# Four joins of a two-layer decoder step: bank release, shared weight buffers, states through eight banks, values in 512 columns

**Trace summary.** One profiled execution on the slowest core, in us unless ns is written; L12 is line 12 of the kernel. 1 busy time (PEld: TensorE's weight loads), 2 busy tenths in 40 slices (PEclk: granted clock), 3 DMA queues, 4 the chain that ended last, 5 costly groups with the idle time before them and its releaser, 6 DMA issues. The chain is left out here.

```text
span 3365.7 us, 47991 instructions
## 1 busy us (share of the span) xinstructions
PE 3049.1 (91%) x19729; PEld 2808.2 (83%) x19729; DVE 1555.0 (46%) x2271; ACT 909.3 (27%) x1419; POOL 144.1 (4%) x100
## 2 busy tenths in 40 slices
PE   5999879799999999997799884699989999999998
PEld 5988757599999999996599774545569999999998
DVE  4199535544323323353699734655233332332332
ACT  3045235432211111123121232365123320110110
POOL 0022100000000000000022000000200000000000
PEclk7999889899999999998699856899889999999999
DMA  4337236221111111112111001131631111111111
GB/s 143 109 101 272 85 120 193 62 88 50 44 44 46 45 46 44 41 40 86 42 44 44 8 15 38 56 135 54 238 125 44 44 44 44 50 41 47 44 46 68
DMA packets 277883, 246.43 MB, mean 73 GB/s; under 512 B 29553, under 2 KB 252754, under 8 KB 275674
## 3 DMA queue, kind: packets, MB, share of 16 engines
q1 hardware_dynamic: 263701, 198.94, 19.4%
q10 hardware_dynamic: 10054, 32.66, 2.8%
q0 software_dynamic: 4000, 13.11, 1.1%
HBM read 216.09 MB, written 62.44 MB: 83 GB/s over the span
## 5 line engine op out<-in xcount | busy, mean ns | idle before, releaser
L235 PE MATMUL ps<-h_given,w_parts_given 128*128 128x352 f32 x6048 | 979.8, 323 | 0.0
L235 PEld LDWEIGHTS ps<-h_given,w_parts_given 128*128 128x128 f32 x6048 | 979.0, 188 | 0.0
L235 PE MATMUL ps<-hidden_ffn,w_parts_given 128*128 128x352 f32 x4176 | 682.3, 325 | 20.9 <-DVE w_parts_given L211 20.9
L235 PEld LDWEIGHTS ps<-hidden_ffn,w_parts_given 128*128 128x128 f32 x4176 | 680.4, 189 | 21.9 <-issue 21.9
L211 DVE TENSOR_TENSOR w_parts_given<-w_given,w_parts_given 128x1024 fp32r<-128x1024 f32 (+2 forms) x154 | 181.9, 1181 | 625.9 <-ACT w_parts_given L207 625.9
L207 ACT ACTIVATE w_parts_given<-w_given 128x1024 fp32r<-128x1024 f32 (+2 forms) x154 | 157.9, 1026 | 911.4 <-PE ps L235 868.6
L1780 DVE TENSOR_TENSOR home<-home,ps 128x1056 f32<-128x1056 f32 (+1 forms) x64 | 80.3, 1254 | 428.8 <-PE ps L235 405.9
L738 DVE SCALAR_TENSOR_TENSOR yT<-uT,taps,yT 128x1024 f32<-128x1024 f32 x120 | 152.7, 1272 | 0.0
L2242 DVE TENSOR_SCALAR_CACHE_REDUCE dv_new<-work,key_value 128x1024 uint8<-128x1024 f32 (+4 forms) x160 | 144.5, 916 | 7.6 <-DMA gvS<-const_chunk_inside 7.6
L235 PE MATMUL ps<-h_given,w_parts_cd 128*128 128x352 f32 x864 | 138.4, 323 | 0.0
L235 PEld LDWEIGHTS ps<-h_given,w_parts_cd 128*128 128x128 f32 x864 | 138.3, 188 | 0.0
(11 more groups left out here) (434 smaller groups left out, 3528.5 us busy)
## 6 DMA issues: line engine op xcount, KB each, us to landing
w_given<-in_w_ffn_gate SPq DMA_DIRECT2D x44, 512.0 KB, 3.8
w_given<-in_w_ffn_up SPq DMA_DIRECT2D x44, 512.0 KB, 3.8
kv_early<-in_cache_dsa_kv SPq DMA_DIRECT2D x60, 256.0 KB, 3.5
w_given<-in_w_ffn_down SPq DMA_DIRECT2D x32, 448.0 KB, 3.5
w_cd<-in_w_in_cd SPq DMA_DIRECT2D x20, 512.0 KB, 3.9
w_qk<-in_w_in_ab SPq DMA_DIRECT2D x18, 512.0 KB, 4.0
x_spill<-home SPq DMA_DIRECT2D x2, 4224.0 KB, 13.6
home<-x_spill SPq DMA_DIRECT2D x2, 4224.0 KB
```

Of the source, the lines that this page charges most:

```text
L235: last = pe.matmul(S.ps[:, j * 1536 + at:j * 1536 + at + size], w[:, k, j, :], x[:, k, t:t + size], start=k == 0 and n == 0, stop=k == kt ...
```

**Starting point.**

| what | value |
|---|---|
| median of 3 runs | 3368.39 us (3367.85 to 3375.69) |
| the profiled execution's time | 3367.38 us |
| its span in the profile | 3365.7 us |
| TensorE matmuls busy | 3049.1 us, 91% |
| VectorE busy | 1555.0 us, 46% |
| ScalarE busy | 909.3 us, 27% |
| GpSimd busy | 144.1 us, 4% |
| TensorE's granted clock, mean | 0.933 of full speed |

**Computes.**

```python
def ab_mix(h, w_in, conv_w, conv_b, ln_g, ln_b, qn, kn, w_out, tab, conv_hist, win_bufs):
    a_lin, a_gate, q, k, v = split_cols(h @ w_in, AB_SPLITS)      # 512, 512, 768, 768, 768 columns
    a_out, conv_st = conv_module(a_lin * jax.nn.sigmoid(a_gate), conv_hist, conv_w, conv_b, ln_g, ln_b)
    q = rmsnorm(q.reshape(shp), qn)
    k = rmsnorm(k.reshape(shp), kn)
    ...
            o, lse = dilated_window_prompt(q[:, :, hs], k[:, :, hs], v[:, :, hs], dil, window, tg)
            st = jnp.stack([k[:, :, hs], v[:, :, hs]], axis=2)[:, -min(window, l_len):]
    ...
    return merged @ w_out, conv_st, win_st

def cd_mix(...):
    cq, ck, cv, c_lr, c_gate, dq, dk, dv, iq, ik, iw = split_cols(h @ w_in, CD_SPLITS)
    ...
    kv_rows = jnp.stack([dk, dv.reshape(dshp)], axis=2)     # dv: 512 columns, the values
    ...
    # the attention then takes exactly topk keys, ties by position
```

**Change tried.** In `entry`, ScalarE's release of the first PSUM bank moves from behind the gain loads to ahead of the input's high parts. `entry` and `qkv_products` share one set of weight buffers, and `entry` loads and splits the first pair of `qkv_products`, on ScalarE and VectorE. The states of layer 0 go through eight PSUM banks, with VectorE and ScalarE copying in turn into places of their own; they are stored with fewer, larger transfers, and the waits for these and the moves of the new rows go into the block of `dilated_prompt`. The values of layer 1 stream 512 columns in one group, from weights that come in four chunks of two `k`; the chunks' arrival buffer is then used by the key counting in place of one of its own.

```diff
             load_weight_pairs(sp, W, KD, CC, w_cols(w, CONV_CH), w_cols(w, 0), there=1)
+            for j in range(2):
+                W.load(sp, j, CC + 1, KD, wk[:, :, 2 * CONV_CH + j * P:2 * CONV_CH + (j + 1) * P])
...
             act.activation(rstd, rstd, ACT.Exp, scale=-0.5).then_inc(rstd_ready, 1)
+            act.sem_inc(W.free[0], 1)
             for k in range(KD):
                 act.wait_ge(normalised, k + 1)
...
-            act.sem_inc(W.free[0], 1)
             for i in range(CC):
-                if i + 1 < CC:
-                    W.high(act, 0, i + 2, KD)
+                W.high(act, 0, i + 2, KD)
                 act.wait_ge(W.product[0], i + 2)
                 act.wait_ge(W.free[1], i + 1)
                 act.activation(by3(gate), slot(S, 0), ACT.Sigmoid).then_inc(W.free[0], 1)
-                if i + 1 < CC:
-                    W.high(act, 1, i + 2, KD)
...
-                if c + 1 < CC:
-                    for j in range(2):
-                        W.low(dve, j, c + 2, KD)
+                for j in range(2):
+                    W.low(dve, j, c + 2, KD)
...
-def qkv_products(nc, S, uT, taps, yT, vS, v_new):
+def qkv_products(nc, S, W, uT, taps, yT, vS, v_new):
...
-        W = Weights(nc, ctx, "qk")
+        BEFORE = CC
...
-            load_weight_pairs(sp, W, KD, QK_PAIRS + V_PAIRS, *w_pairs(w, 2 * CONV_CH))
+            load_weight_pairs(sp, W, KD, QK_PAIRS + V_PAIRS, *w_pairs(w, 2 * CONV_CH), before=BEFORE, there=1)
...
-            multiply_pairs(pe, S, W, KD, 1, S.h)
+            multiply_pairs(pe, S, W, KD, 1, S.h, before=BEFORE)
...
-            for j in range(2):
-                act.sem_inc(W.free[j], 1)
-                W.high(act, j, 1, KD)
...
-            for j in range(2):
-                pool.sem_inc(W.lo_made[j], 1)
-            with pool.Fori(1, QK_PAIRS + V_PAIRS + 1) as n:
+            with pool.Fori(BEFORE + 2, BEFORE + QK_PAIRS + V_PAIRS + 1) as n:
...
+class FirstStates:
+
+
+
+    SLOTS = 8
+
+    def __init__(self, nc, S, uT, vS, v_new, k_rows, v_rows, cached):
+        self.S, self.k_rows, self.v_rows, self.v_new, self.vS = S, k_rows, v_rows, v_new, vS
+        self.turned, self.by_dve, self.by_act = add_sems(nc, "states_turned", "states_by_dve", "states_by_act")
+        self.rows_in, self.stored, self.new_rows = add_sems(nc, "new_rows_in", "states_stored", "new_rows_out")
+        at = lambda first, n: cached.kv[:, first:first + n]
+        qk = lambda f, t: S.qk[:, 6 + f, t * P:(t + 1) * P]
+        last = lambda first: [uT[:, c, first:first + HIST] for c in range(CC)]
+        self.jobs = [(last(U_PROMPT - HIST), HIST, at(0, 512))]
+        self.jobs += [(last(U_PROMPT + n * U_SEQ + L_NEW), HIST, at(512 + n * 512, 512)) for n in range(N_SEQ)]
+        self.jobs += [([S.qk[:, 6 + f, SEQ:T] for f in fs], TS, at(4608 + fs[0] * P, len(fs) * P)) for fs in ((0, 1, 2, 3), (4, 5))]
+        self.jobs += [([qk(0, QT - 1), qk(1, QT - 1)], P, at(5376, 256))]
+        self.jobs += [([qk(2 + f, t) for t in (u, u + 1) for f in range(2)], P, at(5632 + (u - 4) * 256, 512)) for u in (4, 6)]
+        self.jobs += [([qk(4 + f, t) for t in (u, u + 1) for f in range(2)], P, at(6656 + u * 256, 512)) for u in (0, 2, 4, 6)]
+        o, tiles = S.o, lambda first, n: at(first, n * 256).rearrange("p (t x) -> p t x", t=n)
+        keys = [o[name][0, 0].rearrange("(t p) a h d -> p t a (h d)", p=P)[:, :, 0, :] for name in ("win128_p", "win512_p", "win2048_p")]
+        self.stores = [(9, [(o["conv_p"][0, 0], at(0, 512)[0:HIST]),
+                            (o["conv_s"][0].rearrange("n r c -> r n c"), at(512, 4096)[0:HIST].rearrange("r (n c) -> r n c", n=N_SEQ))]),
+                       (12, [(keys[0], tiles(5376, 1))]), (14, [(keys[1], tiles(5632, 4))]), (18, [(keys[2], tiles(6656, 8))])]
+        self.new_keys = (11, k_rows, at(4608, 768)[0:TS])
+
+    def values(self):
+        rows = [self.S.o[name][0, 0].rearrange("t a h d -> t a (h d)") for name in ("win128_p", "win512_p", "win2048_p")]
+        return [(rows[0][:, 1, :], self.vS[:, 0, QT - 1, :]),
+                (rows[1].rearrange("(j r) a x -> j r a x", r=4)[:, :, 1, :], self.vS[:, 1, 1:QT:2, :]),
+                (rows[2].rearrange("(j r) a x -> j r a x", r=8)[:, :, 1, :], self.vS[:, 2, :, :])]
+
+    def tensor(self, pe):
+        for i, (tiles, n, dst) in enumerate(self.jobs):
+            if i >= self.SLOTS:
+                pe.wait_ge(self.by_act if i % 2 else self.by_dve, (i - self.SLOTS) // 2 + 1)
+            for f, tile in enumerate(tiles):
+                last = pe.transpose(self.S.ps[0:n, i % self.SLOTS * BANK + f * P:i % self.SLOTS * BANK + (f + 1) * P], tile, self.S.ident[:, :])
+            last.then_inc(self.turned, 1)
+
+    def turn_of(self, i):
+        tiles, n, dst = self.jobs[i]
+        at = i % self.SLOTS * BANK
+        return dst[0:n], self.S.ps[0:n, at:at + P * len(tiles)]
+
+    def vector(self, dve):
+        for i in range(0, len(self.jobs), 2):
+            dve.wait_ge(self.turned, i + 1)
+            dve.tensor_copy(*self.turn_of(i)).then_inc(self.by_dve, 1)
+
+    def scalar(self, act):
+        for i in range(1, len(self.jobs), 2):
+            act.wait_ge(self.turned, i + 1)
+            act.activation(*self.turn_of(i), ACT.Copy).then_inc(self.by_act, 1)
+        act.dma_start(self.v_rows.rearrange("t (g x) -> t g x", g=3), self.v_new[:, :, :]).then_inc(self.rows_in, 16)
+        act.wait_ge(self.S.v_blocks, 16 * 2 * QT)
+        for dst, src in self.values():
+            act.dma_start(dst, src).then_inc(self.stored, 16)
+
+    def wait_copied(self, sp, jobs):
+        sp.wait_ge(self.by_dve, (jobs + 1) // 2)
+        sp.wait_ge(self.by_act, jobs // 2)
+
+    def sync(self, sp):
+        for jobs, outs in self.stores:
+            self.wait_copied(sp, jobs)
+            for dst, src in outs:
+                sp.dma_start(dst, src).then_inc(self.stored, 16)
+            if jobs == 9:
+                jobs, dst, src = self.new_keys
+                self.wait_copied(sp, jobs)
+                sp.dma_start(dst, src).then_inc(self.rows_in, 16)
+
+    def move_new_rows(self, sp):
+        sp.wait_ge(self.rows_in, 32)
+        for g, name in enumerate(("win128_s", "win512_s", "win2048_s")):
+            out = self.S.o[name][0].rearrange("n t a h d -> n t a (h d)")
+            keep = out.shape[1]
+            for a, rows in ((0, self.k_rows), (1, self.v_rows)):
+                sp.dma_start(out[:, keep - L_NEW:keep, a, :], rows[:, g * GW:(g + 1) * GW].rearrange("(n l) x -> n l x", n=N_SEQ)).then_inc(self.new_rows, 16)
+
+    def wait_stored(self, sp):
+        sp.wait_ge(self.stored, 16 * 8)
+
+    def wait_new_rows(self, sp):
+        sp.wait_ge(self.new_rows, 16 * 6)
+
+
+def layer0_states(nc, S, states, bias_lines):
     with ExitStack() as ctx:
-        (new_rows,) = add_sems(nc, "new_rows_out")
         block = ctx.enter_context(nc.Block())
 
         @block.sync
         def _(sp):
-            count = 0
-            for g, name in enumerate(("win128_s", "win512_s", "win2048_s")):
-                out = o[name][0].rearrange("n t a h d -> n t a (h d)")
-                keep = out.shape[1]
-                for a, rows in ((0, k_rows), (1, v_rows)):
-                    sp.dma_start(out[:, keep - L_NEW:keep, a, :], rows[:, g * GW:(g + 1) * GW].rearrange("(n l) x -> n l x", n=N_SEQ)).then_inc(new_rows, 16)
-                    count += 1
-            sp.wait_ge(new_rows, 16 * count)
+            bias_lines.load(sp)
+            states.sync(sp)
+
+        @block.tensor
+        def _(pe):
+            states.tensor(pe)
+
+        @block.vector
+        def _(dve):
+            states.vector(dve)
+
+        @block.scalar
+        def _(act):
+            states.scalar(act)
 
...
+            states.move_new_rows(sp)
+            states.wait_stored(sp)
...
+            states.wait_new_rows(sp)
...
-        self.keys, self.place = keys, sb("equal_place", [P, 2, S_KEYS])
+        self.keys, self.places = keys, raw[:, :, :, :].rearrange("p m k c -> p (m k c)")
...
+    def place(self, j):
+        n = self.keys.lines[j].shape[1]
+        return self.places[0:self.keys.rows[j], j % 2 * S_KEYS:j % 2 * S_KEYS + n]
...
 def dsa_value_products(nc, S, dvS, dv_new, keys):
 
+    CHUNKS = KD // 2
     with ExitStack() as ctx:
-        W = Weights(nc, ctx, "dv")
-        product, kept = add_sems(nc, "dv_product", "dv_kept")
-        left_out = LeftOut(nc, ctx, keys)
+        raw = ctx.enter_context(nc.sbuf_tensor("w_dv", [P, 2, 2, BANK], F32))
+        parts = Parts(nc, ctx, "w_parts_dv", [KD, BANK])
+        loaded = add_sems(nc, "dv_loaded0", "dv_loaded1")
+        hi_made, lo_made, product, kept = add_sems(nc, "dv_hi_made", "dv_lo_made", "dv_product", "dv_kept")
+        left_out = LeftOut(nc, ctx, keys, raw)
         vps = S.ps[:, 3072:4096].rearrange("p (b c) -> p b c", b=2)
+        w = S.d["w_in_cd"][0].rearrange("(k p) m -> p k m", p=P)[:, :, DV_:DV_ + BANK]
```

(84 more changed lines are left out.)

**Predicted.** The prediction took TensorE as the engine that waits or ends last at each of four joins. Gains of 16 + 6.5 + 14 + 8 = 44.5 us led from 3368.4 to about 3324; it predicted 3325 us, 8 in 10 between 3314 and 3341.

**Outcome.** The kernel now needs 1.1% less time.

The changed kernel took 3335.01 us (median of 4 runs, 3328.88 to 3336.20) against 3372.04 us (4 runs) for the kernel before beside it: a ratio of 0.9885, 95% interval 0.9863 to 0.9907, so 31 to 46 us faster. The profiled execution took 3336.2 us (span 3334.4, granted clock 0.937). TensorE's mean granted clock changes from one execution to the next, and the time with it: of seven further runs of the kernel before, two at 0.932 and 0.934 took 3369.2 and 3366.2 us, five at 0.926 to 0.928 took 3378.3 to 3381.1.

What follows compares the result with a forecast made beforehand.

Steps and rivals of the forecast that it cites:

- First gate product: First projection: unit 0 follows the input's parts piece by piece, the pair ends at 74.4 instead of 91.0; about 16 us gained.
- Join to the query products: Before query and key products: weights already there instead of 11.24 us idle, barrier some 2.4 us later; about 6.5 us gained.
- may cost a little back at its end: VectorE's convolution, after the join to query and key products, starts later against TensorE; possible loss, no size given.
- States: Layer 0 states, 28.6 us: eight banks, two copying engines, no store waited for take some 14 us; about 14 gained.
- Values of layer 1: Layer 1 value products: with chunks the first tile follows the loads, end near 2129 instead of 2137.4; 8 us gained.
- The clock as a way to slower (3399): First pair and value products: trickled starts keep TensorE at its lower clock, adding 25 and about 50 us; slower 0.02.

**Why the prediction was right.**

The forecast was 3325 us with a range of 3314 to 3341, as a sum of four gains (16 + 6.5 + 14 + 8 = 44.5 us). Measured were 3335.01 us, 37.0 us less than before. The main cause is three joins at which TensorE waits less: the first gate product, the states and the values of layer 1, which in the traces gain 18.4, 14.3 and 8.5 us. The join to the query products, forecast at 6.5, gains 3.2 us in the same two traces and nothing against the trace with its own weight buffers put back.

- **First gate product (16 forecast, 18.4 in the trace).** The reason held: the product stood behind a signal and not behind its data. Counted from the moment at which the input was ready, the gain is 17.0 us; the other 1.5 are an input that was ready earlier in that execution. With the signal moved back only behind the input's parts, 9.3 of the 17.0 us were lost: that is what multiplying each piece as it is split is worth. The other 7.7 come from no longer standing behind the issue of the gain loads.
- **Join to the query products (6.5 forecast): the term that was sized too large.** The join itself shrank by 6.8 us, VectorE's later barrier included. The forecast said that the convolution on VectorE would then start later against TensorE and "may cost a little back at its end", and gave that no size. It cost 2.8 to 6.2 us: from the first query product to the end of the value products the four traces with shared buffers and all taps took 268.5 to 269.8 us, the two with own buffers 263.6 and 265.7. From the end of the gate products to the states it is 277.7 us in the changed kernel; with own weight buffers it was 280.9 in the kernel before and 277.6 when they were put back alone. With two of 31 taps left out, the same comparison gave 6.5 us (279.6 with own buffers, 273.0 with shared ones, one trace each). So the convolution is what swallows the gain. VectorE scales a product every 14.24 us where TensorE makes one every 13.33, and its last scaling began 203 to 204 us behind the gate products with either set of buffers, so a head start of TensorE is used up by then. ScalarE waits for that scaling (1.57 us in the changed kernel, none in the four traces with own buffers or fewer taps), TensorE waits for ScalarE (2.77 us against 1.23), and behind this wait it runs for 3.4 us at the lower of its two clock levels, 1.2 GHz, which makes the next 120 matmuls take 15.91 us instead of 14.39.
- **States (14 forecast, 14.3).** With the waits for the stores put back alone the stage took 25.85 us instead of 14.30, so 11.6 us are waits that now lie under the attention. The stores did not come back as a wait there: the attention's own stretch was 92.86 us before, 93.58 after, and 94.93 with the waits put back ahead of it. The rest of the gain, 2.8 us, was not taken apart.
- **Values of layer 1 (8 forecast, 8.5).** With the old values alone the stretch was 104.16 us, as before the change, against 95.64. The products began 5.9 us sooner behind the norm ahead of them and took 2.9 us less. VectorE's counting ended before TensorE, as forecast (2091.6 and 2103.5 us).
- **The clock as a way to slower (3399) did not come about.** The forecast feared that products that start piecewise would run at the lower clock level throughout, the first pair and the values of layer 1. Around the first pair the lower level lasted 10.2 us (36.7 to 47.0 us), of which 4.2 fell into the products; the kernel before had 34.1 us of it (35.0 to 69.1), most of them while TensorE idled. In the value products it covered the first 6.0 us, against 4.1 and 3.4 us in the two groups before.
- **What the sum had no term for.** In the two profiled executions the changed stretches gain 44.4 us, next to the 44.5 forecast; that the sums agree is partly luck, as the first term came out larger and the second smaller. Another 13.0 us are lost in stretches that the change does not touch, which leaves 31.4 us between these two executions, and 37.0 by the medians. 4.5 of the 13.0 are the chunked products of the gated attention: 76.0 us in three of the eight profiled kernels, among them the one before and the shared buffers with two taps less, and 80.5 in the other five. The program there is the same; the granted clock was 0.54 to 0.57 in the three and 0.50 to 0.52 in the five. What decides the clock in that stage stays open. So does a possible cost of the new values: the time from the attention's first scores to the first norm of the gated attention was 1563.2 and 1563.9 us in the two kernels with the old values and 1570.4 to 1574.0 in the six with the new ones, though that stretch lies ahead of the values and its program is the same in all changed kernels. No run tells whether this is chance.

**What to carry to other kernels.**

A wait removed from one engine is a gain only up to the next point where a second, slower engine must have kept pace; compare the two engines' periods over the whole stage (here 13.33 and 14.24 us a unit) and the slack at its end before counting it. Count a stretch from the moment at which its data were ready, or an earlier input is taken for a gain (here 1.5 us). Look first for signals that stand behind something other than the data they guard, and for waits on stores at a stage's end: together they made most of this gain, with no arithmetic changed. Where executions differ by more than the part under study, compare its stretch in the traces, and in more than one trace of the same program: with the same own weight buffers one stretch took 277.6 and 280.9 us.

**What the runs showed of the hardware.**

VectorE's pace is partly GpSimd's doing. In the changed kernel's timeline a multiply-add on 32 columns takes ten times as long when a split runs on GpSimd:

```profile
188.64 0.24 DVE L734 SCALAR_TENSOR_TENSOR yT<-uT,taps,yT 128x32 f32<-128x32 f32 x1
...
189.54 2.82 POOL L211 TENSOR_TENSOR w_parts_ab<-w_ab,w_parts_ab 128x1024 fp32r<-128x1024 f32 x1 [10.23 <-ACT w_parts_ab L207]
190.00 2.42 DVE L734 SCALAR_TENSOR_TENSOR yT<-uT,taps,yT 128x32 f32<-128x32 f32 x1
```

It ends at 192.42, just after the split (192.36). This happens once for each product: VectorE's scalings lie 14.24 us apart while GpSimd splits weights, and 12.07 apart (323.18, 335.24, 347.31) when it has stopped, with the same 16 instructions between two scalings. At 12.07 VectorE would be faster than TensorE. It goes the other way too: in the eight traces the five splits that began within 0.6 us behind a scaling's start took 4.16 to 4.58 us, the others of the stage 2.34 to 3.84. The Trainium skill, "SBUF — State Buffer", section "Who interferes with whom", says that a VectorE instruction with two SBUF inputs contends with a GpSimd instruction that reads SBUF, over ports that are held as an exclusive lock; the trace agrees, with 2.42 us instead of 0.24.

The six moves of new rows, each 0.64 to 0.79 us to issue in the kernel before, took 0.80 for the first and 1.36 to 1.56 for the others when they followed the large stores without a wait between; the attention did not wait for them.
